# Splitting the issue of the feed forward weight stream between SyncE's and ScalarE's hardware queues

**Profiler page.** The page is one execution under the profiler, slowest core; times in us unless marked ns, Lnnn a source line. Parts: engine busy times, 40 slices in busy tenths (PEclk is TensorE's granted clock), DMA queues, the critical chain, the costliest instruction groups (busy, mean ns, idle before and its releaser), DMA issues.

```text
span 856.4 us, 8517 instructions; the slowest of 8 cores (853.4 to 856.4 us)
## 1 busy us (share of the span) xinstructions
PE 613.1 (72%) x3727; PEld 230.3 (27%) x3727; DVE 74.1 (9%) x146; ACT 66.6 (8%) x129; POOL 2.8 (0%) x14
## 2 busy tenths in 40 slices
PE   4998889996878765965656655656665665668885
PEld 1665757892121221710011000000000000002442
DVE  2100264220011100100010000000000000000000
ACT  3200131210030000100010000000000000000000
POOL 1000000000000000000000000000000000000000
PEclk9999999996556678976556555565555555556999
DMA  8999999999999999999999999999999999999996
GB/s 273 342 350 341 332 341 341 341 326 340 346 348 321 346 343 344 322 342 341 350 325 346 341 347 329 340 344 349 330 339 342 346 326 334 345 327 339 346 327 225
DMA packets 42115, 286.41 MB, mean 334 GB/s; under 512 B 4749, under 2 KB 6358, under 8 KB 10459
## 3 DMA queue, kind: packets, MB, share of 16 engines
q1 hardware_dynamic: 41392, 285.41, 98.1%
q10 hardware_dynamic: 688, 0.47, 0.2%
HBM read 285.34 MB, written 0.26 MB: 333 GB/s over the span
## 4 chain that ended last, share of the span: by engine, by line
DMA 89%; PE 8%; DVE 1%; issue 1%; ACT 0%; SPq 0%; ACTq 0%; DVEq 0%
DMA ring<-in_w_gu 23%; DMA ring<-in_w_down 15%; DMA ring<-in_w_gu_last 8%; DMA ring<-in_w_f 7%; DMA ring<-in_w_cq 7%; DMA ring<-in_w_cv 6%; DMA ring<-in_w_co 6%; DMA ring<-in_w_out 6%; DMA ring<-in_w_ck 4%; DMA ring<-in_w_av 4%; PE bank L474 2%; DMA ring<-in_w_hv 1%; PE bank L373 1%; PE bank L351 1%; DMA consts<-in_consts 1%; PE bank L402 1%
## 5 line engine op out<-in xcount | busy, mean ns | idle before, releaser
L677 PE MATMUL bank<-ring,early 128*32 128x512 f32 (+1 forms) x768 | 162.5, 941 | 103.3 <-DMA ring<-in_w_gu 74.9
L373 PE MATMUL bank<-ring,early 128*32 128x512 f32 x600 | 117.6, 876 | 60.9 <-DMA ring<-in_w_down 34.4
L677 PEld LDWEIGHTS bank<-ring,early 128*32 128x32 f32 x768 | 19.5, 138 | 243.8 <-DMA ring<-in_w_gu 167.4
L474 PE MATMUL bank<-h_t,ring 128*128 128x256 f32 x256 | 59.1, 390 | 6.2 <-DMA ring<-in_w_f 6.1
L373 PEld LDWEIGHTS bank<-ring,early 128*32 128x32 f32 x600 | 14.6, 129 | 147.0 <-DMA ring<-in_w_down 66.5
L474 PEld LDWEIGHTS bank<-h_t,ring 128*128 128x128 f32 x256 | 49.2, 194 | 18.2 <-DMA ring<-in_w_f 9.0
L402 PE MATMUL bank<-att_t,rows 128*128 128x128 f32 x320 | 37.0, 276 | 1.1 <-DVE att_t L968 0.6
L402 PEld LDWEIGHTS bank<-att_t,rows 128*128 128x128 f32 x320 | 36.3, 192 | 1.9 <-DVE att_t L968 0.8
L684 PE MATMUL bank<-ones,consts 128*128 128x256 f32 x132 | 35.7, 408 | 0.0
L380 PE MATMUL bank<-ring,early 128*32 128x512 f32 x128 | 20.9, 739 | 17.6 <-DMA ring<-in_w_ck 16.9
L373 PE MATMUL bank<-ring,mix_t 128*32 128x512 f32 x104 | 25.2, 1060 | 9.5 <-DMA ring<-in_w_out 9.5
(11 more groups left out here) (158 smaller groups left out, 295.1 us busy)
## 6 DMA issues: line engine op xcount, KB each, us to landing
ring<-in_w_gu SPq DMA_DIRECT2D x64, 1024.0 KB, 12.3
ring<-in_w_down SPq DMA_DIRECT2D x43, 1024.0 KB, 12.0
ring<-in_w_gu_last SPq DMA_DIRECT2D x32, 768.0 KB, 11.8
ring<-in_w_q SPq DMA_DIRECT2D x16, 1024.0 KB, 14.3
ring<-in_w_cq SPq DMA_DIRECT2D x16, 1024.0 KB, 12.9
ring<-in_w_ck SPq DMA_DIRECT2D x16, 1024.0 KB, 12.3
ring<-in_w_cv SPq DMA_DIRECT2D x16, 1024.0 KB, 12.7
ring<-in_w_co SPq DMA_DIRECT2D x16, 1024.0 KB, 12.1
```

What stands on the lines that cost most here:

```text
L373: mm = nc.tensor.matmul(tile(to, j), operand, w[:, j * NB:(j + 1) * NB], start=first, stop=last)
L474: mm = nc.tensor.matmul(big[1 + h % 2][:, 0:SEQ], w[:, c * P:(c + 1) * P], h_t[:, c, :], start=c == 0, stop=c == DC - 1)
L677: mm = nc.tensor.matmul(tile(to[half], k, width), op_t[:, i, OWN * j:OWN * (j + 1)], w[:, k * width:(k + 1) * width], start=c == 0, stop=c ...
```

**Starting point.**

| what | value |
|---|---|
| time, median of 3 runs | 857.94 us (857.01 to 858.7) |
| the profiled execution's own time | 858.26 us |
| its span on the slowest core (0) | 856.4 us |
| spans of the 8 cores | 853.4 to 856.4 us |
| PE busy | 613.1 us (72%) |
| DVE, ACT busy | 74.1 us (9%), 66.6 us (8%) |
| DMA | 286.41 MB, mean 334 GB/s |
| chain that ended last | DMA 89%, PE 8% |

**Reference program.**

```python
        mix = jnp.concatenate([attn, hg], axis=-1) @ w_out[l]
        x = x + rmsnorm(mix, g[1])
        ...
        x = x + rmsnorm(co, g[4])                       # cross-attention
        hf = rmsnorm(x, g[5])
        gate, up = jnp.split(hf @ w_gate_up[l], 2, axis=-1)
        y = (jax.nn.silu(gate) * up) @ w_down[l]
        x = x + rmsnorm(y, g[6])
```

**Patch.** Granules from the seventeenth of the feed forward part on, with an odd place in the ring order, are issued by ACT instead of SP, save the last one of all. ACT waits for the same two conditions as SP did. Its issues stand among its own work: each group of them ahead of one of its waits on PE reaches four granules further than what that wait is for.

```diff
+        def by_act(g):
+
+            return G_GU[0] + 16 <= g < G_END - 1 and ring_at[g] % 2 == 1
+
         @block.sync
...
-                if g in aside:
+                if g in aside or by_act(g):
                     continue
                 n = ring_at[g]
...
+            def issue(first, end):
+                for g in range(first, end):
+                    if by_act(g):
+                        n = ring_at[g]
+
+                        act.wait_ge(granule_used, ring_order[n - RING] + 1)
+
+                        at, turn = (n - on_the_way(g)) % RING, (n - on_the_way(g)) // RING
+                        act.wait_ge(granule_landed[at], DMA * (turn + 1))
+                        act.dma_start(ring[:, n % RING, 0:stream[g].shape[-1]], stream[g]).then_inc(granule_landed[n % RING], DMA)
+
+            turned_after = (G_GU[1] + 4, G_GU[2] + 4, G_DOWN[1] + 4)
+            issued = G_GU[0]
+
             for s, width in enumerate(FF_STEPS):
+                issue(issued, G_GU[s] + 2 * DC + 4)
                 act.wait_ge(granule_used, G_GU[s] + 2 * DC)
...
                 if s == 2:
                     nc.scalar.preload_act_table_set("natural_log_exp_and_others")
+                issued = turned_after[s] + 4
+                issue(G_GU[s] + 2 * DC + 4, issued)
                 copy_turn(f"g{s}", hid_t[:, FF_AT[s] // P:(FF_AT[s] + width) // P, :].rearrange("p i n -> p (i n)"), width)
+            issue(issued, G_END)
             act.wait_ge(granule_used, G_END)
```

**Forecast.** The prediction took the stretch to be bound by transfer, not by issue. From 857.9 us, -0.5 us of engine time and +0.5 us in the tail gave 857.9 us; it predicted 858.0 us, range 852.5 to 865.5 us.

**Effect.** About level: a run takes 0.14% more time than it did.

The changed kernel takes 858.73 us (median of 20 runs, 857.64 to 860.78) against 857.7 us for the kernel before in the same comparison (20 runs, 856.81 to 858.91). The ratio is 1.0014, with a 95% interval of 1.0008 to 1.002: a loss of about 1 us in 858, small, but outside the noise of this comparison.

A forecast was written before the change was run, and what follows sets the result against it.

The forecast's parts named there:

- That the transfer bounds the stretch and that the issuer does not: From 470 to 800 us: DMA share 1.00 at 337 to 345 GB/s, PE busy about 60 of each 100 us.
- That four stay on their way, two in each queue, and that granules in pairs cost PE nothing: In the split stretch: the wait four places back stays; a pair with fillers takes PE 5.3 us against 6.1 us.
- The gain of 0.5 us from engine time that lay free: Over 380 us: the missing 0.5% of engine time is at most 1.9 us, a quarter expected back, -0.5 us.
- The loss of 0.5 us at the end: In the tail: last odd granule lands nearer the very last or behind it; half of PE's 1.07 us, +0.5 us.
- The sum, 857.9 - 0.5 + 0.5: Whole kernel: time before, less engine time regained, plus loss in the tail, 857.9 us.
- That issuing by ACT costs nothing (0 us in the sum): In the split stretch: ACT has little else to do and its waits stand behind issues four granules further, 0 us.
- The rival, queues that drift apart or disturb the reads, 865 us: In the 380 us: one queue waits for ring places or eight cores' reads suffer, 2% lost; slower in all 0.32.
- the missing share: Over 380 us: the 0.5% of the 16 engines' time that the one queue's packets, at 99.5%, did not take.

**Why the prediction was right.**

**That the transfer bounds the stretch and that the issuer does not: right, and this is the main cause of the result.** The prediction said that moving half of the issues to ACT changes nothing because the 16 engines have no free time. It argued this from a DMA share of 1.00 at 337 to 345 GB/s while PE was busy for 60 of each 100 us. After the change the two queues held the 16 engines for 51.0% and 48.4% of the time, together 99.4%, where SP's queue alone had 99.5%; the rate was 340 and 338 GB/s in two 100 us stretches where it had been 338 and 337. The median time from issue to landing of a 1 MB granule was 12.2 us (12.3 before). Who issues moves no byte faster when the engines have no free time. With half of the columns of ACT's granules left out the kernel took 791.7 us (one run) against 860.6 us for the kernel before on the same chip, and SP's queue rose to 61.9% of the engines' time: the pool is shared, and the bytes, at what their packets cost, set the time. The Trainium skill, "DMA: Bandwidth & Descriptors", section "Queues, rings and completion order", says that SP and ACT each own one ring on each of the same 16 engines, and that each engine goes round-robin between queues, packet by packet. The trace agrees as to the shared engines: what ACT's shorter packets left, 37.4% instead of 48.7% of the time on the slowest cores, SP's queue took. The equal turns are not tested: the two queues had near equal numbers of packets (7935 and 7744), but the kernel itself puts the granules into them in turn.

**That four stay on their way, two in each queue, and that granules in pairs cost PE nothing: right in the main.** The code has five on their way in the third gate and up step and three among the last ten, as before, which the step left out. Granules did land in pairs: ACT's first one took 10.5 us and overtook the one SP had issued just ahead of it, which took 15.0 us. From 496 to 518 us PE then did each pair in 2.5 to 3.6 us and idled 2 to 4 us ahead of the next, in a rhythm of 6 us.

**The gain of 0.5 us from engine time that lay free: did not come.** The prediction took the 0.5% of engine time that the one queue did not hold as idle time. By the packets of all queues on all eight cores the engines were busy for 99.86% (standard error 0.05) of 500 to 750 us before, so 0.14% was free, 0.5 us of 380 at the very most; after it was 99.75% (0.03). The term was sized from one queue's share instead of the engines' whole busy time, and its true size was zero or slightly the other way.

**The loss of 0.5 us at the end: did not come in that form.** It was said that the last odd granule lands nearer to the last one and leaves PE half a granule of work. PE was indeed busy without a pause for 6 us before the last granule, but its weight loads for the last quarter still waited 0.50 us for the transfer (0.56 us before), so the backlog was gone in time. From the first matmul on the last granule to the end it was 6.3 us, against 6.4 us before.

**The sum, 857.9 - 0.5 + 0.5: near the measured 858.7 us, with neither correction borne out.** They had opposite signs and cancel, so the nearness says nothing of them, and the stated range of 852.5 to 865.5 us is far wider than either.

**That issuing by ACT costs nothing (0 us in the sum): not borne out, cause open.** What was measured is a loss of 1.0 us (ratio 1.0014, 1.0008 to 1.002). When ACT issued every granule, on one queue, the ratio was 1.0011 (1.0002 to 1.002), so the loss seems to come without two queues side by side; when the split was kept off the last 24 granules it was 1.0007 (0.9998 to 1.0016), and with only those split 1.0009 (1.0001 to 1.0018). All that these have in common is that ACT issues. The engines' busy share from 500 to 750 us points the same way: 99.75, 99.77 and 99.76% in the three profiles where ACT issues there, 99.86 and 99.87% in the two where SP does (standard errors 0.03 to 0.08); 0.1% of 380 us is 0.4 us. Two ways in which ACT is later than SP stand in the traces:

- A little at each issue. In the chain after, 0.08 us passed from a landing to the start of the transfer that it released through ACT (834.40 to 834.48 us), and 0.06 us through SP (822.55 to 822.61 us). Each issue waits for the landing four back, so about 380 / 12.3 = 31 such steps follow one another in 380 us; if each step by ACT lost 0.02 us, that would be at most 0.6 us. This is an estimate and no run isolates it.
- Now and then more. Where ACT waits for PE ahead of a SiLU or a copy, its next issue came up to 3 us past the landing that released it. With every issue by ACT the loss did not clearly grow. With six granules on their way instead of four, the kernel with SP alone took 870.7 us and the split one 871.8 us; their intervals overlap, so whether a deeper queue hides it is not settled.

**The rival, queues that drift apart or disturb the reads, 865 us: did not happen at this depth.** The queues did shift against each other, by one granule where the split begins, and the landings then came in pairs. More on their way did cost something: with six instead of four, SP alone, the kernel took 870.7 us against 867.6 us on the same chip, ratio 1.0026. Whether that is a disturbance of the reads is not shown.

**What to carry to other kernels.**

Before work is split between queues, add up what all queues take of the 16 engines in that stretch: where they are as full as here (99.86%), a second queue only reordered the landings, and the gain to look for lies in fewer bytes or in packets that are not shorter. Check that the consumer has slack for two pieces at once, since a granule on a queue that starts empty can land ahead of one issued before it. An expected gain from "the missing share" should be sized from the engines' whole busy time, not from one queue's row.

**What the runs showed of the hardware that was not expected.**

- Packets of half the size (4 KB instead of 8 KB, 3 KB instead of 6 KB) cost 12 to 24% more engine time for each byte under eight cores' load (1.43% against 1.15% of 16 engines x 250 us for each MB on the slowest core, 1.30% against 1.16% on core 4), so halving the columns of a transfer saves clearly less than half of its time. Whole granules left out would be another matter; that was not tried.
- More on their way made it slower, not only no faster: 1.0026 (1.0013 to 1.0039) with six instead of four, all issued by SP, where a granule then took 19.0 us to land.
- Pairs of granules went with a higher granted clock of TensorE. From 500 to 820 us the eight cores had 0.57 to 0.62 of full speed before and 0.59 to 0.70 after; with ACT issuing every granule on one queue, without pairs, it was 0.58 to 0.61. At 2.4 GHz as full speed and 1.2 GHz as the lower level, the stretch spent a larger part at the upper one. PE worked about 2 to 4 us and then idled as long, where before it mostly did one granule in 1.9 us and idled 1 to 2 us. It was worth nothing here, as PE waited for transfers.
- The same kernel before took 857.7, 860.6 and 867.6 us on three chips, a spread of 1.2%, eight times the effect studied. Only ratios on one chip can be compared.
